# Attention blocks of a hybrid decoder kernel: logits on both row halves two blocks ahead, values by head pairs, minimum and exponentials one block ahead

## The diff under test

On TensorE:

- The sparse queries are turned by 16 half-array products with the identity in place of 4 transposes, each head on both halves of the partitions, into banks 3 and 1, and from there into two tiles `q_saT`, one per key head.
- `sa_logits`: the first 512 keys use the upper 64 rows, the other 512 the lower ones.
- The product with `notstrict` moves from the end of `sb_sums` to the end of `sb_scores`, before the softplus. `m` is then zero where the mask is, and VectorE's two products with `strict` per block go.
- `sa_values` works on a pair of heads, alternating column halves, in blocks 2, 4 and 6 and behind the loop; `probT` gets a third buffer.
- In the loop: `sa_turn(n)` in place of `sa_turn(n-1)`, `sb_scores(n+1)` ahead of `sb_values(n)`, and logits two blocks ahead.

On ScalarE the exponential of head n+1 stands behind the weights `a` of block n, the copy of turned probabilities ahead of them. On VectorE minimum, exponential's scaling and copy are a block ahead, and the `ada` pieces 12 to 15 stand ahead of the loop; so do GpSimd's transfers for them, and its `g_rows` transfers move from block 4 to block 0.

```diff
-    probT = [hr((4 + u) * D, D) for u in range(2)]
+    probT = [hr((4 if u < 2 else 6) * D + u * D, D) for u in range(3)]
...
-            transpose4(3, q_raw["sa"]).then_inc(sem("qsaT_done"), 1)
             pe.wait_ge(sem("kT_dve"), 2)
+            for g, dst in ((0, 3), (1, 1)):
+                for i in range(HB):
+                    h = HB * g + i
+                    for u in range(2):
+                        last = pe.matmul(bank(dst)[u * HD:(u + 1) * HD, i * P:(i + 1) * P],
+                                            q_raw["sa"][:, h * HD:(h + 1) * HD], ident, start=True, stop=True)
+                last.then_inc(sem("qsaT_done"), 1)
             for n in range(3):
-                if n == 2:
-                    pe.wait_ge(sem("qT_ready"), 1)
+                if n == 1:
+                    pe.wait_ge(sem("qT_ready"), 3)
                 own(C_GATE + n, n, "gate_done")
...
             def sa_logits(n):
-                e = slice(n % 2 * HD, (n % 2 + 1) * HD)
+                g, i = divmod(n, HB)
                 if n:
                     pe.wait_ge(sem("l_read"), n)
                 for half in range(2):
-                    last = pe.matmul(bank(4 + half), q_T["sa"][e, n // 2 * P:(n // 2 + 1) * P],
-                                     k_saT[e, n // 4, half * HALF:(half + 1) * HALF], start=True, stop=True)
+                    e = slice(half * HD, (half + 1) * HD)
+                    last = pe.matmul(bank(4 + half), q_saT[g][e, i * P:(i + 1) * P],
+                                     k_saT[e, g, half * HALF:(half + 1) * HALF], start=True, stop=True)
...
                 for s in range(NT):
-                    last = pe.matmul(ps[n % 2 * HD:(n % 2 + 1) * HD, 3, n // 2 * P:(n // 2 + 1) * P],
-                                     v_sa[:, s, n // 4 * HD:(n // 4 + 1) * HD], probT[n % 2][:, s * P:(s + 1) * P],
-                                     start=(s == 0), stop=(s == NT - 1))
+                    for u in range(2):
+                        last = pe.matmul(ps[u * HD:(u + 1) * HD, 3, pair * P:(pair + 1) * P],
+                                         v_sa[:, s, pair // 2 * HD:(pair // 2 + 1) * HD], probT[(2 * pair + u) % 3][:, s * P:(s + 1) * P],
+                                         start=(s == 0), stop=(s == NT - 1), skip_group_check=True)
...
                 if n:
-                    sa_turn(n - 1)
+                    sa_turn(n)
                 else:
                     own(C_LAST_GATE, 3, "gate_done", 0, KC // 2)
-                sb_values(n)
                 if n + 1 < NT:
                     sb_scores(n + 1)
-                if n + 1 < NT:
-                    sa_logits(n + 1)
+                sb_values(n)
                 if n == 0:
+                    sa_logits(1)
+                    sa_turn(0)
                     own(C_LAST_GATE, 3, "gate_done", KC // 2, KC)
-                if n == 1:
-                    pe.wait_ge(sem("gate_kept"), 4)
-                if n:
-                    sa_values(n - 1)
+                if n + 2 < NT:
+                    sa_logits(n + 2)
+                if n >= 2 and n % 2 == 0:
+                    sa_values(n // 2 - 1)
```

More of the change, by code:

```diff
@@ L461, in sb_scores @@
                         e = slice(hb * HD, (hb + 1) * HD)
[L462 to L466, removed]
+                        pe.matmul(ps[:, hb, j * w_q:(j + 1) * w_q], k_sbT[e, j, s * P:(s + 1) * P],
+                                  q_T["sb"][e, j * P + q0:(j + 1) * P], start=(j == 0), stop=False,
+                                  skip_group_check=True)
+                for hb in range(2):
+                    pe.matmul(ps[:, hb, 0:HB * w_q].rearrange("p (j q) -> p j q", j=HB)[:, :, 0:STEP], ident,
+                              consts["notstrict"].rearrange("p (j q) -> p j q", j=HB), start=False, stop=False,
+                              skip_group_check=True).then_inc(sem(f"z_done{hb}"), 1)
             ring_wait(pe, C_VSB)
@@ L539, in _ @@
             pe.wait_ge(sem("gate_kept"), 3)
-            pe.wait_ge(sem("qT_ready"), 2)
             sa_logits(0)
@@ L773, in _ @@
                 keep_sb_keys(j)
-            act.wait_ge(sem("qsaT_done"), 1)
-            act.copy(q_T["sa"], bank(3)).then_inc(sem("qT_ready"), 1)
+            for g, src in ((0, 3), (1, 1)):
+                act.wait_ge(sem("qsaT_done"), g + 1)
+                act.copy(q_saT[g], bank(src)).then_inc(sem("qT_ready"), 1)
             for n in range(3):
@@ L806, in keep_turned, with keep_prob @@
                 act.wait_ge(sem("turn_done"), n + 1)
-                if n >= 2:
-                    act.wait_ge(sem("sa_done"), n - 1)
-                act.copy(probT[n % 2][:, 0:HALF], bank(6)).then_inc(sem("pT_act"), 1)
-            for n in range(NT):
-                cols = slice(0, HB * nq(n)[0])
-                if n:
-                    softplus(n)
+                if n >= 3:
+                    act.wait_ge(sem("sa_done"), (n - 1) // 2)
+                act.copy(probT[n % 3][:, 0:HALF], bank(6)).then_inc(sem("pT_act"), 1)
+            def keep_prob(n):
                 act.wait_ge(sem("l_read"), n + 1)
@@ L819, in _ @@
                                accum_out=sums[:, n:n + 1]).then_inc(sem("p_done"), 1)
+            for n in range(NT):
+                cols = slice(0, HB * nq(n)[0])
+                if n:
+                    softplus(n)
+                    if n == 1:
+                        keep_prob(1)
+                    keep_turned(n - 1)
                 for hb in range(2):
@@ L1055, in keep_turned, with smallest, scale_prob @@
                 dve.wait_ge(sem("turn_done"), n + 1)
-                if n >= 2:
-                    dve.wait_ge(sem("sa_done"), n - 1)
-                dve.tensor_copy(probT[n % 2][:, HALF:D], bank(7)).then_inc(sem("pT_dve"), 1)
-            strict = consts["strict"].rearrange("p (j q) -> p j q", j=HB)
+                if n >= 3:
+                    dve.wait_ge(sem("sa_done"), (n - 1) // 2)
+                dve.tensor_copy(probT[n % 3][:, HALF:D], bank(7)).then_inc(sem("pT_dve"), 1)
+            def smallest(n):
+                dve.wait_ge(sem("l_done"), n + 1)
+                if n >= 2:
+                    dve.wait_ge(sem("p_done"), n - 1)
+                dve.tensor_tensor_reduce(logit[n % 2], two(4), work[:], -1.0, 3.0e38, ALU.add, ALU.min,
+                                         neg_max[:, n:n + 1]).then_inc(sem("l_read"), 1)
+            def scale_prob(n):
+                dve.wait_ge(sem("p_done"), n + 1)
+                order(dve.reciprocal(inv_sums[:, n:n + 1], sums[:, n:n + 1]))
+                dve.tensor_scalar(prob[n % 2], prob[n % 2], inv_sums[:, n:n + 1], None, ALU.mult).then_inc(sem("p_scaled"), 1)
             for n in range(NT):
@@ L1245, in _ @@
             pool.wait_ge(sem("rstd_ready"), 3)
-            for j in range(SUM_EARLY + 2):
+            for j in range(ADA_PIECES):
                 ada_piece(j)
```

69 lines of the change are left out of this document (32 added, 37 removed).

## What the kernel has to compute

```python
# stick-breaking heads, strictly causal, no softmax
z = einsum('bqhd,bshd->bhqs', qb, k) * scale
log_fail = where(strict, log_sigmoid(-z), 0.0)
between = cumsum(log_fail, axis=3, reverse=True) - log_fail
a = where(strict, exp(log_sigmoid(z) + between), 0.0)
o_sb = einsum('bhqs,bshd->bqhd', a, v)
# sparse heads: an indexer picks 256 keys per query, then
logits = einsum('bqhgd,bqkhd->bqhgk', qb, kg) * scale    # 4 heads share a key head
p = softmax(where(valid, logits, -inf))
o_sa = einsum('bqhgk,bqkhd->bqhgd', p, vg)
```

## Baseline

| | us |
|---|---|
| median of 3 runs | 827.97 (826.95 to 830.7) |
| the profiled execution | 827.65 |
| its span, first to last instruction, on core 5 | 825.8 |
| spans of the 8 cores | 796.6, 799.4, 800.9, 798.2, 824.5, 825.8, 793.9, 798.4 |
| TensorE busy in the span | 669.7 (81%) |
| VectorE busy | 512.3 (62%) |
| ScalarE, GpSimd busy | 166.8 (20%), 177.1 (21%) |
| DMA | 206.1 MB; 16 engines 90% busy or more in nearly every slice from 413 us on |
| attention loop and exit, from the first logits to the first projection | 282.8 to 363.2 |

### Its profile

One profiled execution on the slowest core, in us unless ns is written; L12 is line 12 of the kernel. 1 busy time (PEld: TensorE's weight loads), 2 busy tenths in 40 slices (PEclk: granted clock), 3 DMA queues, 4 the chain that ended last, 5 costly groups with the idle time before them and its releaser, 6 DMA issues.

```text
span 825.8 us, 6571 instructions; the slowest of 8 cores (793.9 to 825.8 us)
## 1 busy us (share of the span) xinstructions
PE 669.7 (81%) x2168; PEld 342.8 (42%) x2168; DVE 512.3 (62%) x1088; ACT 166.8 (20%) x395; POOL 177.1 (21%) x167
## 2 busy tenths in 40 slices
PE   3899999999999999999967768676684965748665
PEld 3836654444444467654743233332331322213221
DVE  6625644899994166432568485674947758485444
ACT  3035412201002135531212020020201002010002
POOL 1000100000000012200052515334152442425420
PEclk8578888888999999999978989989899897989999
DMA  8999364202951251118699999999999999999993
GB/s 256 334 332 329 138 219 154 90 16 90 305 186 51 102 192 37 54 52 294 215 300 342 344 336 334 338 342 339 340 334 341 340 341 330 337 335 345 341 337 139
DMA packets 28404, 206.10 MB, mean 250 GB/s; under 512 B 3665, under 2 KB 3665, under 8 KB 6865
## 3 DMA queue, kind: packets, MB, share of 16 engines
q0 software_dynamic: 21312, 153.63, 54.7%
q1 hardware_dynamic: 7056, 52.04, 19.0%
q10 hardware_dynamic: 2, 0.02, 0.0%
HBM read 205.14 MB, written 0.52 MB: 249 GB/s over the span
## 4 chain that ended last, share of the span: by engine, by line
PE 55%; DMA 29%; DVE 10%; issue 3%; ACT 2%; SPq 0%; POOL 0%; DVEq 0%; ACTq 0%
DMA kv_room<-in_experts,eid 14%; PE ps L667 12%; PE ps L385 8%; DMA h_room<-in_experts,eid 7%; PE ps L353 7%; PE ps L479 7%; DMA ada_room<-in_experts,eid 5%; PE ps L409 5%; DMA ring<-in_w_ada_cols 3%; PE ps L573 2%; PE ps L597 2%; PE ps L533 2%; PE ps L516 2%; PE ps L433 1%; PE ps L487 1%
## 5 line engine op out<-in xcount | busy, mean ns | idle before, releaser
L667 PE MATMUL ps<-kv_room,h_room 128*128 128x512 f32 x252 | 126.6, 637 | 52.8 <-DVE h_room L1211 52.8
L667 PE MATMUL ps<-h_room 128*128 128x512 f32 x208 | 109.4, 664 | 54.9 <-DVE h_room L1211 54.8
L1219 DVE CUSTOM_DVE_ANT_0 sig<-kv_room,later 128x1024 f32<-128x1024 f32 x63 | 77.1, 1224 | 67.3 <-DMA kv_room<-in_experts,eid 67.2
L667 PEld LDWEIGHTS ps<-kv_room,h_room 128*128 128x128 f32 x252 | 47.7, 201 | 129.3 <-DVE h_room L1211 83.3
L1219 DVE CUSTOM_DVE_ANT_0 sig<-h_room,later 128x1024 f32<-128x1024 f32 x52 | 63.7, 1225 | 57.5 <-DMA h_room<-in_experts,eid 57.4
L1281 POOL DMA_INDIRECT kv_room<-in_experts,eid x63 | 76.5, 1214 | 105.2 <-PE ps L667 102.0
L1281 POOL DMA_INDIRECT h_room<-in_experts,eid x52 | 61.6, 1185 | 153.0 <-PE ps L667 98.1
L667 PEld LDWEIGHTS ps<-h_room 128*128 128x128 f32 x208 | 40.8, 209 | 119.9 <-DVE h_room L1211 80.8
L883 ACT ACTIVATE h_room<-h_room 128x1 f32<-128x1 f32 x128 | 26.0, 203 | 306.9 <-DVE h_room L1219 306.9
L385 PE MATMUL ps<-h_room,ring 128*128 128x512 f32 x128 | 67.8, 701 | 1.2 <-ACT kv_room L736 0.8
L353 PE MATMUL ps<-ring,h_room 128*128 128x512 f32 x112 | 57.4, 675 | 2.4 <-ACT h_room L706 2.4
(11 more groups left out here) (206 smaller groups left out, 794.9 us busy)
## 6 DMA issues: line engine op xcount, KB each, us to landing
ada_room<-in_w_ada_rest POOLq DMA_DIRECT2D x16, 1024.0 KB, 6.0
ring<-in_w_gate SPq DMA_DIRECT2D x4, 2048.0 KB, 9.3
ring<-in_w_ada_cols SPq DMA_DIRECT2D x3, 2048.0 KB, 18.8
ring<-in_w_query SPq DMA_DIRECT2D x3, 2048.0 KB, 13.6
h_room<-in_xT SPq DMA_DIRECT2D x16, 256.0 KB, 17.1
ring<-in_w_up SPq DMA_DIRECT2D x2, 2048.0 KB, 9.4
ring<-in_w_out SPq DMA_DIRECT2D x2, 2048.0 KB, 10.6
ada_room<-in_w_ada_cols SPq DMA_DIRECT2D x2, 1024.0 KB, 28.3
```

What stands on the lines that cost most here:

```text
L667: last = pe.matmul(bank(half), diag[j % DIAGS], rows[j % ROWBUFS][:, D + half * HALF:D + (half + 1) * HALF], start=(j == 0), stop=(j == NP ...
L1219: dve.tensor_tensor_reduce(prod[j % 2], rows[j % ROWBUFS][:, 0:D], h2, 1.0, 0.0, ALU.mult, ALU.add, dots[:, j:j + 1]).then_inc(sem("dot_do ...
```

## Measured

Change in run time: -0.76%.

| | before | changed |
|---|---|---|
| median of 4 runs, us | 828.22 (826.95 to 830.7) | 821.29 (820.46 to 822.54) |
| ratio | | 0.9924, 95% interval [0.9895, 0.9953] |
| the profiled execution | 827.65 | 820.73 |
| its span | 825.8 (core 5) | 818.9 (core 2) |

A second series of five rounds gave 0.9897 [0.988, 0.9915].

What follows compares the result with a forecast made beforehand. TensorE's work in a block bounds the attention, with the loop scores, softplus, clamp, sums almost level. Terms 6.7 - 1.0 + 3.0 - 1.8 - 0.6 = 6.3 us gave 821.7 us against the median; range 818 to 826.5.

Steps and rivals of the forecast that it cites:

- Term 1: Logits and sparse values: logits 0.9 to 1.0 us instead of 1.75, a head pair 1.9 instead of 2 x 1.89.
- ordered passes: Two logits products need three passes of 0.43 us, not two, costing 2.0 us; shares a 20% chance with a longer loop.
- Term 2: Mask product behind the scores: both together 1.65 us, two more switches a block 0.3, VectorE's edge product gone -0.26.
- Term 3: New loop order: blocks 1 to 6 take 46.2 us against 52.96, a gain of 6.7.
- Term 4: Entry, up to the sums of block 1: net 1.0 us longer, with the stretch at clock 0.50 left in.
- Term 5: Exit, from the last sums to the first projection: 9.4 us instead of 12.4, a gain of 3.0.
- Term 6: Ahead of the loop: turning the sparse queries costs 1.8 us, the mask in block 0's scores 0.6.
- Term 7: Four `ada` pieces moved ahead of the loop cost nothing; the clamp of block 0 still has 8 us.
- better than the sum: Attention: no stretch at clock 0.50 (+1.7 us) and cheaper switches, giving 819 us; chance 12%.
- The longer loop: ScalarE half a microsecond late in blocks 1, 3, 5 and 6: gain 2 us smaller, 823.7 us; chance 20%.
- No pairing: New half-array products in logits, values and queries don't run side by side: 9 us slower, 837 us; chance 4%.
- The fallen clock: Clock falls in the loop, 1.7 us per stretch; with seven more stretches the time is 833 us; chance 6%.

Runs made afterwards that it cites:

- run 1: Changed kernel with both logits products of a head on the same 64 rows; first logits to first projection 73.96 us, against 68.62 in the changed kernel.
- run 4: Kernel before with only split logits and the new turning of queries; first logits to first projection 73.96 us, against 78.66 before.
- run 2: Changed kernel with a pair's values run one head after the other; first logits to first projection 73.43 us, against 68.62.
- run 6: Changed kernel with the mask product back in the sums and VectorE's `strict` products back; first logits to first projection 69.63 us, against 68.62.
- run 3: Changed kernel with stick-breaking values ahead of the next scores again; first logits to first projection 71.55 us where the clock held, against 68.62.
- run 7: Changed kernel with `ada` pieces 12 to 15 and their transfers back in blocks 0 to 3; 825.3 and 825.6 us, against at most 819.3.
- run 8: Changed kernel with two pairs' values split over even and odd blocks, queries turned by seven full transposes and two half products; ratio 0.9865 to the kernel before.

## Afterwards

### Where the prediction held and where it failed

The median was 0.4 us from the forecast, and faster than before, as forecast. By the terms this is luck in good part: errors of 3 us one way and 2.4 the other cancelled. Against the profiled execution's 6.3 I had, the entry gave 2.2 more and the loop 0.9 more, the stages ahead of the logits 1.6 less and the rest 0.8 less: 6.9, which is also what the whole shows.

**Term 1, held.** Pair 1.90 as forecast. Logits 1.06, not 0.95, which is the 0.95 and the switch of 0.1 that I listed behind it. Against its true partner of one half in the same place, 1.91 (run 1), the saving is 0.85. Behind the scores, as in run 4, the split logits take 0.98 from start to start, and 1.06 only behind a product on column halves. The ordered passes of the rival would have been 1.3. The rule behind it (the Trainium skill, TensorE: Matmul & The Clock Gate, Part 3: products start and end in program order) doesn't hold here for the column halves. Two logits products could keep that order and still overlap in their passes; but in run 2, as I read its starts, a product of the second half starts ahead of the last one of the first. It gets ahead by some three passes, not more.

**Term 2, held: two more switches cost 0.3 a block.** In the chain scores with mask came to 1.65, exactly as worked out, and nothing seems to be left for the second switch. That is the chain's way of counting. Start to start they grew from 0.97 to 1.65 in block 4. Four mask passes of 0.11 are 0.45 of that; the other 0.23 is the scores' last pass pair (0.09 more ahead of the mask), the mask's first pass (0.05) and its last (0.09). The logits, which now stand behind column halves, pay 0.08 (1.91 against 1.84). Together 0.31. The Trainium skill (TensorEngine Tiling (Array Packing), Key Properties) says that a change of the tiling mode drains the array; the trace agrees, with 0.05 to 0.09 us at a time. The mask's move as a whole still pays: +0.5 (run 6).

**Term 3, held in its mechanism, 0.8 short.** Forecast 5.4, 7.8, 6.8, 8.7, 8.4, 9.1 and a gain of 6.7; measured 5.22, 7.56, 6.74, 8.54, 8.28, 9.06 and 7.56. Each block is set by the length I named: TensorE waits in 3, 5 and 6 alone, and runs 1 and 3 take these apart from 2 and 4. In block 1 the two lengths are level, since either run lengthens it in full. The waits of 0.55 to 1.02 are those forecast. Of the 0.8, 0.6 lie in blocks 1, 2 and 4, 0.16 to 0.24 in each. In block 4 (8.54 for 8.7) the sums fell by 0.39 and not 0.34, since the sum behind the mask product is 0.05 shorter too, the logits by 0.78 and not 0.7, and my list held switches of 0.4 where 0.3 were added.

**Term 4, the step that failed.** I forecast an entry 1.0 longer, with the stretch at 0.50 kept, "since the narrow work before it stays": 16.05. It was 13.89, and that stretch was gone. Of the 2.2 us, 1.7 are the clock; the rest is the work, which grew by 0.53 against a core whose clock held before (13.36), not by 1.0. Start to start, logits 1.06, turn 0.93 and mask with the scores' last pass 0.68 come in, 2.67, where I had 3.05; 0.45 in the sums and 1.68 on the two other logits go, where I had 2.04. Why the clock holds isn't settled. With split logits no core had a stretch at 0.50 in the entry, none of 64 in eight profiles (the changed kernel twice, runs 2 to 4 and 6 to 8); with logits on one half 3 of 8 had one before and 3 of 8 in run 1. So it goes with the logits, and the narrow work that I blamed isn't enough for it, since it is the same in run 1 and in the changed kernel. What makes the chip decide, the runs don't show.

**Term 5, held:** 9.34 for 9.4. **Term 6, held,** a little dear: 1.65 for 1.8 at full clock (run 4, 80.09 for 78.44), 1.74 on core 2 (2.26 for 0.52), and 0.45 for the mask instead of 0.6. My own sum was wrong: 32 x 0.06 / 0.81 + 0.15 is 2.5, and less 0.52 that is 2.0.

**Term 7, right on the slow core, wrong as "at nothing".** On core 2 the clamp was ready 13 us early (I said 8). But that cover belongs to the core at 0.81. At full clock it is under 0.9 us and on one core nil, so the place is a limit for any further gain ahead of the loop. And I costed the move by what it might lose, not by what leaving the pieces would have cost the faster loop: 3 us and more (run 7).

**What I didn't foresee** is the 4.0 us before the logits, where the queries and the mask explain 2.1 on an undisturbed core (80.54 for 78.44). The other 1.9 is the stretch at 0.81: it lasts some 160 us wherever it starts, before from 54 us, in the profiled changed execution from 66 or 74, so that it reached further into this stage. In the second profile of the changed kernel it started at 55 us and the stage took 82.6 to 82.9, which is those 2.1 above the 80.5 to 80.7 before. "Nothing in the change touches that" may be true, but where it falls isn't fixed. This loss hid what the clock in the entry brought. The undisturbed difference of 8.4 is the better measure of the change, and near the case "better than the sum", to which I gave 12%: its stretch at 0.50 did stay away, though its cheaper switches didn't come.

**The rivals.** The longer loop is out: blocks 3, 5 and 6 match to 0.12. No pairing is out (runs 1 and 2 price it). The fallen clock didn't come in the changed kernel's loop, but did in two neighbours of it (runs 3 and 7), in run 3 at 1.5 to 1.7 us for a stretch of 3.4.

### What to carry to other kernels

Write down, for every block, the bound engine's own work and the loop through the other engines, and cost an edit only by the longer: 0.85 us saved in each of eight places gave its full value in the small blocks and nothing in the last. Then look for work that can go from blocks of the one kind to blocks of the other, as in run 8. Products for two halves of the array must alternate in the program, since a group of 16 passes for one half shuts the other out but for its last three. Count a step from its start to the next one's start when you price a switch between full and half array, since a chain may book it to a neighbour. And a cover read on the slowest core must be read on an undisturbed one too, because work that hangs on transfers, as the `ada` pieces do with their 46 us on both, doesn't slow down with its clock.

### What the runs showed of the hardware

- Two products of two passes with 512 columns on different row halves take 1.06 us, on the same half 1.91. Products on different column halves seem to start out of their line by about three passes of 0.109 us, not more (run 2).
- The last pass ahead of a change between full array, row halves and column halves takes 0.20 us where it takes 0.11 without a change (the last pass pair of block 4's scores, ahead of the mask and ahead of the logits). Two more changes a block cost 0.31.
- The granted clock of 0.81 for some 160 us, on two neighbouring cores or two such pairs at once in the profiles here, costs 24 to 29 us in an execution, and starts between 53 and 74 us.
- In entry and loop the granted clock of 0.50 comes in pieces of 3.4 us (twice that on two cores in run 7), after narrow work (run 1) or after waits (run 3), on some cores and not on others that run the same program at the same time.
